# Six of 99 weight products read their moving operand from a shifted start, backwards, or in turns of its halves

### What is the reference?

```python
def _hybrid_layer(h, norm_w, w_in, ...):
    u = _rmsnorm(h, norm_w)
    proj = jnp.matmul(u, w_in.astype(jnp.float32))
    (ml_q, ml_k, ml_v, ml_o, ml_z, ml_i, ml_f,
     dn_qkv, dn_z, dn_b, dn_a, gate_a, gate_b) = jnp.split(proj, idx, axis=-1)
    h_a = _mlstm_chunkwise(...)           # from ml_q, ml_k, ml_v
    ...
    h_b = _gated_delta_chunkwise(...)     # from dn_qkv
    ...
    return sigmoid(gate_a) * (h_a @ w_out[:ML_WIDTH]) + sigmoid(gate_b) * (h_b @ w_out[ML_WIDTH:])
```

### What does the change do?

A slot of the ring becomes 16 columns longer, so its pitch is 4160 instead of 4096 bytes in each partition. The jobs `dq0`, `dv0` and `dz0` write and read their halves 2, 4 and 8 columns (8, 16 and 32 bytes) into the slot. `mq0` reads the moving columns from the last to the first and writes its PSUM columns in that order too. `mk0` and `mv0` read 4 (or 2) columns of the first half, then 4 (or 2) of the second half, in turns, and write PSUM in the same order. Each column keeps its place in the result. The other products read as before.

```diff
--- before.py
+++ after.py
@@ -611,8 +611,8 @@
         return ctx.enter_context(nc.sbuf_tensor(name, shape, dt))
 
     raw = sb("weight_raw", [P, RAW, CH * NC])
-    whi = sb("weight_hi", [P, RING, 2 * NC], F32R)
-    wlo = sb("weight_lo", [P, RING, 2 * NC], F32R)
+    whi = sb("weight_hi", [P, RING, 2 * NC + 16], F32R)
+    wlo = sb("weight_lo", [P, RING, 2 * NC + 16], F32R)
     lhi = sb("lhs_hi", [P, LRING, 2, T], F32R)
     llo = sb("lhs_lo", [P, LRING, 2, T], F32R)
     xhi = sb("x_hi", [P, KD, T], F32R)
@@ -811,6 +811,13 @@
 
     def split_size(idx):
         return halves_of(idx) * width(idx)
+
+    SHIFT = {"dq0": 2, "dv0": 4, "dz0": 8}
+
+    def ring(t, idx, lo, n):
+
+        at_ = SHIFT.get(JOBS[HALVES[idx][0]][0], 0) + lo
+        return t[:, idx % RING, at_:at_ + n]
 
     CHUNKS = NH // 2
 
@@ -1321,7 +1328,7 @@
                 for s in evictions(JOBS[j - 2][0]):
                     w.wait_ge(*at(*s))
             for kk in range(half):
-                wh, wl = (t[:, idx % RING, kk * n:(kk + 1) * n] for t in (whi, wlo))
+                wh, wl = (ring(t, idx, kk * n, n) for t in (whi, wlo))
                 if source == "acts":
                     xh, xl = (t[:, LNUM[idx] % LRING, kk] for t in (lhi, llo))
                 else:
@@ -1331,6 +1338,25 @@
                     e.matmul(pair[0][0:n, 0:T], wh, xh, start=first, stop=False)
                     e.matmul(pair[0][0:n, 0:T], wl, xh, start=False, stop=False)
                     m = e.matmul(pair[0][0:n, 0:T], wh, xl, start=False, stop=last)
+                    continue
+                if name == "mq0":
+                    for i in tiles:
+                        s = slice(i * P, (i + 1) * P)
+                        e.matmul(pair[i][:, ::-1], xh[:, s], wh[:, ::-1], start=first, stop=False)
+                        e.matmul(pair[i][:, ::-1], xh[:, s], wl[:, ::-1], start=False, stop=False)
+                        m = e.matmul(pair[i][:, ::-1], xl[:, s], wh[:, ::-1], start=False, stop=last)
+                    continue
+                if name in ("mk0", "mv0"):
+                    width_of = 4 if name == "mk0" else 2
+
+                    def woven(t):
+                        return t.rearrange("p (a b c) -> p b a c", a=2, c=width_of)
+
+                    for i in tiles:
+                        s = slice(i * P, (i + 1) * P)
+                        e.matmul(woven(pair[i][:, :]), xh[:, s], woven(wh), start=first, stop=False)
+                        e.matmul(woven(pair[i][:, :]), xh[:, s], woven(wl), start=False, stop=False)
+                        m = e.matmul(woven(pair[i][:, :]), xl[:, s], woven(wh), start=False, stop=last)
                     continue
                 for i in tiles:
                     s = slice(i * P, (i + 1) * P)
@@ -1717,7 +1743,7 @@
                 w.wait_ge(sem(f"dma:raw{idx // 2 % RAW}"), LANDED[idx // 2])
             if idx >= RING:
                 w.wait_ge(sem("pe:gemm"), idx - RING + 1)
-            copy(whi[:, idx % RING, 0:n], raw[:, idx // 2 % RAW, (idx % 2) * n:(idx % 2 + 1) * n]).then_inc(sem("act:hi"))
+            copy(ring(whi, idx, 0, n), raw[:, idx // 2 % RAW, (idx % 2) * n:(idx % 2 + 1) * n]).then_inc(sem("act:hi"))
 
         def split_rows(idx):
             l, k = LNUM[idx], rows_of(idx)
@@ -2264,8 +2290,8 @@
         def split(idx):
             n = split_size(idx)
             w.wait_ge(sem("act:hi"), idx + 1)
-            tt(wlo[:, idx % RING, 0:n], raw[:, idx // 2 % RAW, (idx % 2) * n:(idx % 2 + 1) * n],
-               whi[:, idx % RING, 0:n].bitcast(F32), ALU.subtract).then_inc(sem("dve:lo"))
+            tt(ring(wlo, idx, 0, n), raw[:, idx // 2 % RAW, (idx % 2) * n:(idx % 2 + 1) * n],
+               ring(whi, idx, 0, n).bitcast(F32), ALU.subtract).then_inc(sem("dve:lo"))
 
         def split_rows(idx):
             l, k = LNUM[idx], rows_of(idx)
```

### Where does the old version spend its time?

The page is one execution under the profiler, slowest core; times in us unless marked ns, Lnnn a source line. Parts: engine busy times, 40 slices in busy tenths (PEclk is TensorE's granted clock), DMA queues, the critical chain, the costliest instruction groups (busy, mean ns, idle before and its releaser), DMA issues.

```text
span 2362.8 us, 28417 instructions
## 1 busy us (share of the span) xinstructions
PE 2349.8 (99%) x11414; PEld 1933.5 (82%) x11414; DVE 1429.8 (61%) x1706; ACT 1180.2 (50%) x1687; POOL 258.9 (11%) x344
## 2 busy tenths in 40 slices
PE   9999999999999999999999999999999999999998
PEld 7888888888888888888888778788888888888887
DVE  6655665675566555665865556476455455557775
ACT  6544454554445444555645455465444444445654
POOL 0063005306300530000000010000000000000000
PEclk9999999999999999999999999999999999999999
DMA  6565457546545755666675454456655655655554
GB/s 212 196 175 167 146 184 186 178 143 178 170 148 182 187 171 162 230 205 203 207 231 167 147 177 143 143 204 209 195 194 180 195 194 181 195 191 190 191 194 142
DMA packets 241073, 430.79 MB, mean 182 GB/s; under 512 B 32212, under 2 KB 35933, under 8 KB 240942
## 3 DMA queue, kind: packets, MB, share of 16 engines
q1 hardware_dynamic: 227808, 413.38, 54.7%
q10 hardware_dynamic: 13134, 15.60, 2.2%
HBM read 423.66 MB, written 5.29 MB: 182 GB/s over the span
## 4 chain that ended last, share of the span: by engine, by line
PE 98%; DMA 1%; DVE 0%; ACT 0%; issue 0%; ACTq 0%; SPq 0%; POOLq 0%; POOL 0%; DVEq 0%
PE gemm L1337 30%; PE gemm L1339 30%; PE gemm L1338 30%; PE side L919 3%; DMA weight_raw<-in_w_in_dram 1%; PE side L1014 1%; PE side L1260 1%; PE side L1275 0%; PE side L1299 0%; PE side L1073 0%; PE side L1018 0%; PE side L1229 0%; PE side L1143 0%; PE side L1134 0%; PE side L1059 0%
## 5 line engine op out<-in xcount | busy, mean ns | idle before, releaser
L1752 DVE TENSOR_TENSOR weight_lo<-weight_raw,weight_hi 128x1024 fp32r<-128x1024 f32 x780 | 965.3, 1241 | 738.5 <-ACT weight_hi L1365 736.8
L1365 ACT ACTIVATE weight_hi<-weight_raw 128x1024 fp32r<-128x1024 f32 x780 | 821.8, 1056 | 857.7 <-PE gemm L1339 819.6
L1337 PE MATMUL gemm<-weight_hi,x_hi 128*128 128x512 f32 x2368 | 937.6, 396 | 0.9 <-DVE x_lo L1758 0.9
L1339 PE MATMUL gemm<-weight_hi,x_lo 128*128 128x512 f32 x2368 | 922.7, 390 | 0.0
L1338 PE MATMUL gemm<-weight_lo,x_hi 128*128 128x512 f32 x2368 | 922.0, 389 | 0.0
L1337 PEld LDWEIGHTS gemm<-weight_hi,x_hi 128*128 128x128 f32 x2368 | 444.8, 188 | 97.8 <-issue 7.9
L1339 PEld LDWEIGHTS gemm<-weight_hi,x_lo 128*128 128x128 f32 x2368 | 444.5, 188 | 94.2
L1338 PEld LDWEIGHTS gemm<-weight_lo,x_hi 128*128 128x128 f32 x2368 | 445.0, 188 | 88.7 <-issue 0.5
L1337 PE MATMUL gemm<-weight_hi,lhs_hi 128*128 128x512 f32 x736 | 287.1, 390 | 0.0
L1339 PE MATMUL gemm<-weight_hi,lhs_lo 128*128 128x512 f32 x736 | 286.4, 389 | 0.0
L1338 PE MATMUL gemm<-weight_lo,lhs_hi 128*128 128x512 f32 x736 | 286.3, 389 | 0.0
(11 more groups left out here) (199 smaller groups left out, 1037.7 us busy)
## 6 DMA issues: line engine op xcount, KB each, us to landing
weight_raw<-in_w_in_dram SPq DMA_DIRECT2D x207, 1024.0 KB, 5.1
weight_raw<-in_w_out_dram SPq DMA_DIRECT2D x48, 1024.0 KB, 5.1
weight_raw<-in_w_gate_dram SPq DMA_DIRECT2D x44, 1024.0 KB, 5.2
weight_raw<-in_w_up_dram SPq DMA_DIRECT2D x44, 1024.0 KB, 5.2
weight_raw<-in_w_down_dram SPq DMA_DIRECT2D x44, 1024.0 KB, 5.0
arena<-rel_line ACTq DMA_DIRECT2D x8, 384.0 KB, 5.0
arena<-delta_blocks ACTq DMA_DIRECT2D x16, 128.0 KB, 5.8
arena<-in_x_dram ACTq DMA_DIRECT2D x4, 512.0 KB, 6.6
```

What stands on the lines that cost most here:

```text
L1337: e.matmul(pair[i][:, :], xh[:, s], wh, start=first, stop=False)
L1339: m = e.matmul(pair[i][:, :], xl[:, s], wh, start=False, stop=last)
L1365: return e.activation(o, i, ACT.Copy, scale=scale)
L1752: return e.tensor_tensor(o, x, y, op)
```

### What were the times without the change?

| | |
|---|---|
| Median time of the kernel before (2 runs) | 2365.52 us (2364.99 to 2366.05) |
| Span of the profiled execution, by its profile | 2362.8 us |
| TensorE matmul busy (PE) | 2349.8 us, 99% |
| TensorE weight load busy (PEld, beside the matmuls) | 1933.5 us, 82% |
| VectorE busy (DVE) | 1429.8 us, 61% |
| ScalarE busy (ACT) | 1180.2 us, 50% |
| DMA | 430.79 MB, 182 GB/s over the span |

### What was predicted before the run?

The prediction took TensorE to bound the kernel, with 98% of the span. All six products keeping 226.7 ns, plus 1.5 us for small differences, gave 2365.5 + 1.5 = 2367 us, range 2362 to 2414 us.

### Faster or slower?

Change in run time: +2.0%.

The changed kernel takes 2413.49 us (two runs, 2413.46 to 2413.53) against 2365.52 us: 48.0 us more, a ratio of 1.0205 with a 95% interval of 1.0189 to 1.0222. The profiled execution has a span of 2411.7 us, 48.9 us longer than before.

What follows compares the result with a forecast made beforehand.

Steps and rivals of the forecast that it cites:

- The six are 576 matmuls, 130.6 us.: Weight products with changed reading on TensorE: six products of 96 matmuls, 21.8 us each, starting 226.7 ns apart, no instruction added.
- Turns of 4 or of 2 columns keep neighbours together: probably 0.: Two products reading and writing their halves by turns, 43.5 us of matmuls: probably no added time.
- Backwards is the likeliest to cost: at half rate it adds 21.8 us.: The one product read and written backwards: likeliest to cost, 21.8 us more at half rate, giving 2387 us.
- A shifted start feeds one contiguous run: I expect 0.: Three products reading from 8, 16 or 32 bytes further on, 65.3 us of matmuls: no added time.
- A somewhat slower write would stay hidden.: Splits filling the ring: 1056 ns on ScalarE, 1241 ns on VectorE, hidden behind one slot's 12 matmuls of 2.72 us.
- The rival that was named: Array fed at half rate in backwards and both woven products: 288 matmuls, 65.3 us more, 2431 us; over 2% slower: 0.14.

### Why the prediction went wrong

**The main cause.** The change made every weight product slower, not only the six whose reading it changed. The ring slots were made 16 columns longer to make room for the shifted starts, and with that alone, no product reading otherwise, the kernel took 2401.57 us against 2364.53 us: 37.0 of the 48.0 us. The other 11 us are the reading orders (alone, with the slots of the kernel before, they made it 2377.94 us, 13.4 us more), most of them in the product read in turns of 2 columns: its gaps took 31.0 us in the changed kernel and 21.8 us with the longer slots alone. A product's matmul starts 226.7 ns after the last one when its moving operand (the ring) and its stationary operand (the activations behind the ring) lie at the distances of the kernel before, and up to 233.3 ns after it at others. In the kernel before these distances are whole multiples of 512 bytes, by the shapes of the buffers. With the ring at its old pitch, the moving operands 192 bytes (`weight_hi`) and 448 bytes (`weight_lo`) further on and the stationary ones 512, all products ran at 233.3 ns and the kernel took 2422.44 us. With `weight_hi` left in place, `weight_lo` 256 bytes and the stationary operands 320 bytes further on, which gives the same distances, it again ran at 233.3 ns and took 2420.69 us. With everything 192 bytes further on, distances kept, it ran at 227.1 ns and took 2366.01 us.

**"The six are 576 matmuls, 130.6 us."** This step failed. The prediction took these 130.6 us of the six products as all that the change exposes, and put the other products at nothing without a reason. That products are on the critical path was right (98% of the chain before and after), and for the same reason 4.0 ns on each of 8685 gaps in the other 86 products cost 34.8 us. The diff's first two lines, the longer slots, were read as mere room. Of the addresses no term was in the sum.

**"Turns of 4 or of 2 columns keep neighbours together: probably 0."** Wrong in size: the expected 0 was 11.8 us for the two products, in a kernel with the reading orders alone. Reading in turns of 2 columns cost 104 ns a matmul (331.7 against 227.7 ns), 9.8 us on its product; reading and writing in turns of 4 cost 22 ns (255.0 against 232.8), 2.1 us. With the write made straight the turns of 2 still took 331.7 ns, and with only the PSUM write in turns of 2 another product took 233.0 ns against 232.8: the read of SBUF costs it, the write nothing. The Trainium skill, in the page "SBUF — State Buffer", section "Door 1: The DMA port swizzle", states that at least two hits on each 16-byte line are needed for full bandwidth, and that each access that crosses to a new line pays a penalty. Turns of 2 columns take two fp32 of a line at each visit and cross twice as often as a contiguous read; at 1.46 times the time, this case agrees with the penalty, and two hits were not enough. Turns of 4 columns take a line's worth at each visit, and their 22 ns aren't explained by that count.

**"Backwards is the likeliest to cost: at half rate it adds 21.8 us."** As a rival it was far too dear. With the slots of the kernel before, backwards costs 6.7 ns a matmul, 0.6 us in all (233.4 against 226.7 ns), with the PSUM write backwards or straight. Matmuls whose operands had been moved ran at 233.3 ns too; whether that has the same cause was not tried.

**"A shifted start feeds one contiguous run: I expect 0."** Near enough: beside the same products in the kernel with the longer slots alone, the three grew by 0.5 us together (66.2 against 65.7 us). A shift in slots of the old length was not tried. It is the same kind of term as the pitch, a start that lies elsewhere, and would have deserved the question for all products.

**"A somewhat slower write would stay hidden."** This was not put to the test: the splits took 1244 and 1056 ns, against 1241 and 1056 before, so the write did not become slower.

**The rival that was named**, half rate in the backwards and both turning products, 2431 us, did not come: together the three took 12.5 us in a kernel that had nothing else changed (2377.94 us). The forecast of about no change was wrong; that the time of 2413.49 us still fell inside the range, at its upper end, was luck, as it came for another reason than the one that the end was drawn for.

**What stays open.** The runs show that the distance counts, not how. Moving the stationary operands also moved all buffers behind them, but other engines that use these aren't the cause: in the 179 gaps in which neither VectorE nor ScalarE nor GpSimd had an instruction running, the kernel with the moving operands further on still took 233.0 ns, and the kernel before 226.9 ns in 87 such gaps. The distance to `weight_raw`, where the DMA writes, isn't either: it changed by 192 bytes when everything else moved, at no cost. The distance between `weight_hi` and `weight_lo` grew by 256 bytes in both slow layouts, but also for the first slot of the changed kernel, whose later matmuls ran at 227 ns. That leaves TensorE's own two reads as the likeliest. That the weight load, which runs beside the matmuls (busy 82% of the span in the kernel before, they 99%), and the moving read disturb each other is an argument, not a measurement.

### What carries over to other kernels?

Padding a buffer that feeds TensorE can change every matmul that reads it, and so can a buffer put between its moving and its stationary operand: after any change of layout compare the start-to-start gap of untouched matmuls with the old one before explaining anything else. Where a kernel is bound by back-to-back matmuls, a few unused columns between moving and stationary operands are a parameter to measure (no layout tried here was faster than that of the kernel before), and a free start for a shift should be made without changing the pitch of the slots. Reordering cost nothing here in the PSUM write (turns of 2 columns, 0.2 ns a matmul) and much in the moving read (the same turns, 104 ns).

### What did the hardware show that was not expected?

- The distance between moving and stationary operand in SBUF set the rate of matmuls of 512 columns in fp32r, the rounded fp32 of these operands: 226.7 ns at the distances of the kernel before, 233.3 ns where those of `weight_hi` had grown by 320 bytes and those of `weight_lo` by 64. The difference, 6.6 ns, is about 16 cycles at the level of 2.4 GHz (granted 0.998 or more in all runs); that is arithmetic, not a shown cause. The Trainium skill, in the page "SBUF — State Buffer", section "Who interferes with whom", gives TensorE two independent read ports, one for the moving operand and one for the weight load. Here the rate depended on where the two operands lay towards each other, 226.7 or 233.3 ns, so the independence of the ports did not make their places indifferent; whether the two reads meet in time was not measured.
- Not every new distance costs. At a pitch of 4160 bytes the distances to the stationary operand grew by 512, 448, 384 and 320 bytes for the four slots of `weight_hi`, and by 256 bytes less for those of `weight_lo`; the mean gaps were 228.7, 230.2, 232.8 and 233.0 ns. In the first slot, which comes after the slowest, the second to fifth gap took 229.5 to 234.5 ns and the last four 226.6 to 227.6 ns, close to the kernel before.
- A PSUM bank written in turns of 2 columns from its two halves cost nothing (233.0 against 232.8 ns).
